# Identity matmuls in the pauses of TensorE, in a two-layer encoder trunk

**Profile.** How to read it: one execution, slowest core, us unless ns; L and a number is a source line. 1 busy time by engine, 2 the same in 40 slices (tenths; PEclk the granted TensorE clock), 3 DMA queues, 4 the chain that set the end, 5 groups by cost and what they waited for, 6 DMA issues and landing times.

```text
span 1459.0 us, 18832 instructions
## 1 busy us (share of the span) xinstructions
PE 1378.7 (94%) x6882; PEld 703.8 (48%) x6882; DVE 541.6 (37%) x1205; ACT 279.9 (19%) x555; POOL 34.5 (2%) x45
## 2 busy tenths in 40 slices
PE   5988989999999999999959888999999999999996
PEld 2435445454544544445438644554454544545443
DVE  1357353233232332323346963433223232232323
ACT  1026321111111111111123441111111111111111
POOL 2011000000000000000010000000000000000000
PEclk8999999999999999999989988999999999999998
DMA  8969974999999999999982146689999999999991
GB/s 336 376 210 323 353 283 185 391 421 421 421 422 422 422 422 422 422 422 422 421 320 88 59 173 258 248 333 407 415 413 417 409 414 418 417 408 412 415 415 51
DMA packets 82329, 510.93 MB, mean 350 GB/s; under 512 B 16958, under 2 KB 19053, under 8 KB 23657
## 3 DMA queue, kind: packets, MB, share of 16 engines
q1 hardware_dynamic: 80441, 507.81, 85.8%
q10 hardware_dynamic: 1472, 2.24, 0.4%
q0 software_dynamic: 368, 0.25, 0.2%
HBM read 507.20 MB, written 3.06 MB: 350 GB/s over the span
## 4 chain that ended last, share of the span: by engine, by line
PE 77%; DVE 6%; DMA 2%; issue 1%; ACT 0%; SPq 0%; DVEq 0%; ACTq 0%
PE bank L1691 31%; PE bank L1732 16%; PE bank L1670 9%; PE bank L1562 9%; DVE W L1997 4%; PE bank L1594 2%; PE bank L2150 2%; PE bank L1712 2%; PE bank L1700 1%; DMA ring<-in_pw_w 1%; PE bank L1637 1%; DMA W<-in_sh_w_down 1%; PE bank L2080 1%; PE bank L1703 1%; PE bank L2094 0%
## 5 line engine op out<-in xcount | busy, mean ns | idle before, releaser
L1732 PE MATMUL bank<-ring,W 128*64 128x512 f32 x1056 | 241.1, 598 | 1.2 <-DVE W L1487 1.2
L1691 PE MATMUL bank<-ring,W 128*64 128x512 f32 x1088 | 239.4, 592 | 1.9 <-DVE W L1440 0.9
L1691 PE MATMUL bank<-ring,hT 128*64 128x512 f32 x1024 | 225.2, 592 | 0.0
L1499 DVE SCALAR_TENSOR_TENSOR split<-bank,W,split 128x512 fp32r<-128x512 f32 x132 | 99.0, 750 | 192.1 <-ACT split L1311 187.5
L1472 DVE TENSOR_TENSOR W<-W,bank 128x256 f32<-128x256 f32 x66 | 41.2, 624 | 337.1 <-ACT W L1300 337.1
L1562 PE MATMUL bank<-pick,split 128*128 128x256 f32 x1088 | 162.0, 292 | 0.0
L1691 PEld LDWEIGHTS bank<-ring,W 128*64 128x64 f32 x1088 | 79.5, 137 | 155.5 <-issue 155.5
L1691 PEld LDWEIGHTS bank<-ring,hT 128*64 128x64 f32 x1024 | 73.5, 137 | 146.2 <-issue 146.2
L1670 PE MATMUL bank<-split,pickT 128*128 128x512 f32 x528 | 140.6, 408 | 3.3 <-DVE split L1499 3.3
L1562 PEld LDWEIGHTS bank<-pick,split 128*128 128x128 f32 x1088 | 138.5, 191 | 1.0 <-issue 1.0
L1311 ACT ACTIVATE split<-bank,W 128x512 fp32r<-128x512 f32 x132 | 90.7, 687 | 251.2 <-PE bank L1732 251.2
(11 more groups left out here) (273 smaller groups left out, 1016.7 us busy)
## 6 DMA issues: line engine op xcount, KB each, us to landing
ring<-in_exp_w_gate SPq DMA_DIRECT2D x132, 1024.0 KB, 11.1
ring<-in_exp_w_up SPq DMA_DIRECT2D x132, 1024.0 KB, 13.2
ring<-in_exp_w_down SPq DMA_DIRECT2D x132, 1024.0 KB, 11.4
ring<-in_ada_w SPq DMA_DIRECT2D x40, 1024.0 KB, 6.7
W<-in_ada_w SPq DMA_DIRECT2D x8, 1024.0 KB, 16.4
ring<-in_pw_w SPq DMA_DIRECT2D x4, 2048.0 KB, 14.1
ring<-in_w_in SPq DMA_DIRECT2D x4, 1952.0 KB, 13.9
ring<-in_w_out SPq DMA_DIRECT2D x1, 4096.0 KB, 16.0
```

The source lines that it names most:

```text
L1499: dve.scalar_tensor_tensor(O_lo[:, cols], banks[6 + h][:, :], gslot[:, 0:1], O_hi[:, cols].bitcast(F32), ALU.mult, ALU.subtract).then_inc( ...
L1691: last = pe.matmul(banks[4][64 * b:64 * b + 64, :], xgT[v][:, k, c0:c0 + 64], gu(slot(2 * u + b), k), start=(k == 0), stop=(k == KC - 1))
L1732: last = pe.matmul(banks[6 + h][64 * b:64 * b + 64, :], UT[:, j, 64 * b:64 * b + 64], down(slot(2 * u + b), j, h), start=(j == 0), stop=(j ...
```

**Old kernel.**

| what | value |
|---|---|
| time, median of 3 runs | 1458.91 us (1455.89 to 1460.62) |
| profiled execution, its own time | 1461.08 us |
| its span | 1459.0 us |
| TensorE (PE) busy | 1378.7 us, 94% of the span |
| VectorE (DVE) busy | 541.6 us, 37% |
| granted TensorE clock, mean | 0.973 |
| chain that ended last | PE 77%, DVE 6%, DMA 2% |

**Reference program.**

```python
def reference(x, c, ...):
    c_act = jax.nn.silu(c)
    for l in range(DEPTH):                       # 2
        mod = (c_act @ ada_w[l] + ada_b[l])[:, None, :]
        sh1, sc1, g1, sh2, sc2, g2 = jnp.split(mod, 6, axis=-1)
        h = rms_norm(x, norm1_w[l]) * (1 + sc1) + sh1
        mix = attention_mixer(h, ...) if l % 2 == 0 else conformer_conv(h, ...)
        x = x + g1 * mix
        h = rms_norm(x, norm2_w[l]) * (1 + sc2) + sh2
        x = x + g2 * moe_ffn(h, ...)
    return x

def conformer_conv(h, ...):
    a = h @ pw1_w + pw1_b
    g = a[..., :D_MODEL] * jax.nn.sigmoid(a[..., D_MODEL:])
    y = depthwise_conv(g, dw_w) + dw_b           # width 31
    y = jax.nn.silu(layer_norm(y, ln_w, ln_b))
    return y @ pw2_w + pw2_b
```

**Modification.** TensorE gets matmuls whose operands are both the 128x128 identity and whose result nobody reads, 90 in all, at nine places in its stream. They stand before waits that end pauses: between the last units of ada_w (11 and 3) and after the picking of their row (6), between the two tiles of `turn_rows` at the end of attention and of the convolution (12 each), before `turn_rows` of the first expert stage (14), after the transposes that open the convolution (6), ahead of `depthwise(6)` (14), and in the mean over the chunks (12).

```diff
-        def turn_rows(pe, s, first_bank):
+        def keep_busy(pe, bank, n):
+
+            for _ in range(n):
+                pe.matmul(bank[:, P:2 * P], ident, ident, start=True, stop=True)
+
+        def turn_rows(pe, s, first_bank, between):
             for t in range(TT):
+                if t == 1:
+                    keep_busy(pe, banks[first_bank], between)
                 wait_norm(pe, s, "xn", t + 1)
...
-                    multiply_units(pe, 3, KC, banks[7], c_rep0)
+                    multiply_units(pe, 3, 6, banks[7], c_rep0)
+                    keep_busy(pe, banks[4], 11)
+                    multiply_units(pe, 6, 7, banks[7], c_rep0)
+                    keep_busy(pe, banks[4], 3)
+                    multiply_units(pe, 7, KC, banks[7], c_rep0)
                     pe.wait_ge(row_copied, 1)
...
                     last.then_inc(picked, 1)
+                    keep_busy(pe, banks[4], 6)
...
-                    turn_rows(pe, nx, 4)
+                    turn_rows(pe, nx, 4, 12)
...
                     if nx:
                         pe.wait_ge(gated, 4)
-                        turn_rows(pe, nx, 0)
+                        keep_busy(pe, banks[7], 14)
+                        turn_rows(pe, nx, 0, 0)
...
                     last.then_inc(rows_turned, 1)
+                    keep_busy(pe, banks[6], 6)
                     pe.wait_ge(pw1_in, 64)
...
                     pw1(7)
+                    keep_busy(pe, banks[1], 14)
                     depthwise(6)
...
-                    for m in Y_ORDER[:-2]:
+                    for m in Y_ORDER[:-3]:
                         add_to_mean(m)
+                    keep_busy(pe, banks[1], 12)
+                    add_to_mean(Y_ORDER[-3])
                     depthwise(7)
...
-                    turn_rows(pe, nx, 0)
+                    turn_rows(pe, nx, 0, 12)
```

**After the run.** New time over old: 0.9951, so close to no change.

The kernel takes 1451.12 us (median of 20 runs) against 1458.28 us before (20 runs in turn with them). The ratio is 0.9951, with a 95% interval of 0.9938 to 0.9964: 7.1 us less, between 5.2 and 9.0. The profiled execution took 1450.38 us, its span is 1448.4 us.

What follows compares the result with a forecast made beforehand. TensorE was taken to bound most of the span, at half clock for some microseconds after each pause. Four gains summed to 9.8 us, less 1.5 for a wait on ada_w, about 8.4 as stated: 1450.5 us, range 1446 to 1456.

Steps and rivals of the forecast that it cites:

- The mean of the convolution: Depthwise chunk 7 behind the mean's wait takes 5.88 us against 3.66; 3.2 us lost there, of which 2 counted.
- The start of the first expert stage: Second tile's transposes and the router's 16 matmuls run slow; about 0.7 and 1.7 us back, so 2.4 us.
- The first pointwise matmuls: In the convolution, at half clock from 766.23 to about 772; 2.9 us back, VectorE's filter taps starting as much earlier.
- The projection of attention: Starts at 37.0 us and runs five microseconds at half speed; about 2.5 us back.
- The 1.5 us that the prediction held back: Taken off the sum for a wait on ada_w later in attention, whose transfers run without a gap.
- Its four gains of 9.8 us: Projection 2.5, start of first expert stage 2.4, first pointwise matmuls 2.9, depthwise chunk behind the mean's wait 2.
- The second expert stage: TensorE waits 1.80 us for the shared weights, so a faster router brings nothing there.
- The strongest way to a slower kernel: Half-clock added matmuls outlast pauses after first expert stage and in the mean by some 4 us: 1463 us; slower 0.06.

Runs made afterwards that it cites:

- the longer stream: 46 matmuls of a 1x1 corner added to the kernel before, in one place, ahead of the seventh unit of ada_w; ratio 0.9980, 2.9 us less.
- the last four groups alone: The change with only the groups inside the convolution kept (6, 14, 12 and 12 matmuls), against the kernel before; ratio 0.9982, 2.6 us less.

**Why the sum came out right though one step failed and one was missing.**

The time came out as forecast (1450.5 us predicted, 1451.12 us measured), but partly by luck: one forecast gain of 2.5 us isn't there, two were taken too large, and about 2 us come from something that the prediction didn't have. The main cause of the 7.1 us is the clock: behind three pauses that the added matmuls shorten, the work that waits runs faster, about 4.9 us in all by the traces; the rest goes with where code lies. With 1x1 matmuls in all nine places, which do nearly no work, 2.9 us of the 7.1 were left (ratio 0.9980, interval 0.9967 to 0.9994), and the mean granted clock stayed at the 0.973 to 0.979 of the kernel before, where the change had 0.982 to 0.992.

- **The mean of the convolution: right.** The prediction counted 2 us of 3.2 that it put down as lost there at half clock. From the last filter tap to the end of the mean it takes 5.51 or 5.52 us in each of the four traces with 12 full matmuls ahead and 7.20 to 8.26 us (mean 7.79) in the four without: 2.3 us (and 2.75, not 3.2, against the kernel before alone). With 1x1 matmuls in their place the clock fell, and the depthwise chunk took 5.44 us and not 3.66.
- **The start of the first expert stage: right in kind, too large.** Forecast 2.4 us. From the transposes to the shared experts' first matmul the means are 13.92 us without the matmuls between the tiles and 12.32 with: 1.6 us. The second tile's transposes are fast, but then comes a wait of about 2 us at the border of the stages, where nothing was added; the clock held behind it in two of four traces (router matmuls 1.95 us) and fell in the other two (2.86 and 3.53 us).
- **The first pointwise matmuls: right in kind, too large.** Forecast 2.9 us; from the first of them to the last filter tap the means of four traces are 85.08 us without the six matmuls behind the convolution's first transposes and 84.03 with them, so 1.05. The single values overlap (84.44 to 85.82 without, 82.69 to 84.98 with), so this size is the least sure. The clock is still at half speed for part of this stretch with the matmuls added, where they end 1 to 2 us before the weights land. With the added matmuls of the convolution alone, these six ran at half clock, 2.93 us, and the weights were there before they ended, so they delayed the stage.
- **The projection of attention: wrong.** The prediction took 2.5 us for a start at full clock. The step that failed is that this work lies on the path. Behind the projection TensorE waits for a copy that VectorE makes only after the next unit of ada_w has landed, and that landing came at 81 to 84 us in every trace, however long the projection took (38.9 to 41.7 us). With the first three groups turned into 1x1 matmuls the projection took 41.33 us, and yet the heads' first matmuls began at 84.71, against 85.33 in the change; the ratio was 0.9956, against 0.9951. A shorter projection even gives some back: the wait behind it grows (3.92 us against 1.89), the clock falls in it, and the next eight matmuls take 4.51 us and not 2.82 (2.82 us behind the two shortest of these waits in eight traces, 4.17 to 5.46 behind the other six). The 1.5 us that the prediction held back for a wait on ada_w "later in attention" pointed at the right transfers and at the wrong place. (Its four gains of 9.8 us less these 1.5 are 8.3 us, not the 8.4 that it states.)
- **The second expert stage: right.** No gain was forecast because the shared weights land late; TensorE now waits 2.64 us for them where it waited 1.80.
- **What was missing: about 2 us at the end of the first expert stage.** From the last scatter to the first pointwise matmul it takes 21.78 us in the kernel before and 19.25 to 20.04 (mean 19.73) in the six traces with something added ahead. With the added matmuls of the convolution alone, and so nothing ahead, it was 22.84, of which some 1.7 are the delay by the six slow matmuls. It isn't the work in the pauses: the kernel before, with 46 1x1 matmuls near the start and nothing else, had 20.04 us there, a ratio of 0.9980 (0.9966 to 0.9995) and an unchanged clock. TensorE's stream jumps at this place; before, two packets of code are fetched together and it waits 3.22 us, with the longer stream one is, and it waits 1.66. That the fetch makes the wait is read from this agreement; no run changed the fetch by itself.

The four sizes sum to 1.6 + 1.05 + 2.3 + 2.05 = 7.0 us, within the 5.2 to 9.0 measured; each is a difference of a few traces, so that they fit this well is luck too. Of the nine groups only three are seen to pay: the 12 at the end of attention, the 12 in the mean and, least surely, the 6 that open the convolution. The 14 ahead of the third depthwise chunk of the convolution, for instance, left 4.8 us of its pause idle, and the chunk took 5.08 to 6.34 us with them and 5.08 to 6.49 without.

The matmuls also cost more than the 0.15 to 0.23 us each that the prediction took: 12 of them took 2.84 us at full clock (0.24 each), six took 2.93 at half. The strongest way to a slower kernel, matmuls that outlast their pauses at half clock, exists in one place (these 2.93 us) but not in the sum.

**What to carry to other kernels.**

Filling a pause pays where the work right behind it ends the path: first ask of each stretch what its successor waits for, since a faster stretch ahead of a late transfer only lengthens the wait, and a longer wait can let the clock fall again. Instructions added anywhere also move the code behind them: here 46 that did next to nothing, in one place, brought a ratio of 0.9980. So compare with as many instructions that do no work, at the same places, before crediting the work. A gain of half a per cent is better read from one stretch over several traces than from two spans.

**What the runs showed of the hardware.**

**Code fetched at a jump.** At the end of the first expert stage the wait behind TensorE's jumps is 2.9 to 3.2 us when the instruction queue fetches two packets together, and 1.66 to 2.10 us when it fetches one. The end of the second expert stage shows the same pair: 3.13 and 3.31 us in the two traces where two packets came together, 1.5 to 2.2 us in the others. There the two kernels with 3.1 and 3.3 us (1x1 matmuls in all nine places, or in the first three) have as many added matmuls as the change itself, which waits 1.62 us. So the position of the code doesn't decide alone; why their fetches differ stays open. A packet holds 0.48 MB / 29, about 16.5 KB, by the profile of the kernel before. The Trainium skill, "Advanced Engine Details and Errata", section "ISA Cache", has cache lines of 16 KB, or 256 instructions; the packets' size agrees with that. The 46 matmuls of the longer stream brought 184 instructions (19016 against 18832), so by an estimate from that page they move the code by most of one such line.

**Behind the same short wait the clock falls in one trace and holds in another.** The same 2.2 us wait ahead of the heads' transposes stands in all eight traces. From the first of these transposes to the first of the probabilities' it took 12.65 us in four of them and 14.22 or 14.23 us in the other four. What was added doesn't order them: the change is among the fast, and the change with 18 more 1x1 matmuls among the slow. What does is not shown; three of the kernels, measured together, were all fast, and three others, measured together on another chip, all slow. The stretch in the kernel before:

```profile
112.00:116.00 4.00, 3.18 (x20) 1.77 (x20) 3.97 (x7) 1.63 (x2) 1.20 (x1) 0.71 1.05 258
```

and with the last four groups alone:

```profile
112.00:116.00 4.00, 3.49 (x27) 2.44 (x28) 3.97 (x7) 2.03 (x3) 0.89 (x1) 1.00 1.06 239
```

A granted clock of 0.71 there, against 1.00, goes with the 1.6 us that this stretch took longer. The Trainium skill, "TensorE: Matmul & The Clock Gate", section "What's actually happening", says that the number of slow matmuls varies from run to run of the same kernel. These eight traces are of eight kernels and can't show that; the mean granted clock of one kernel, which went from 0.982 to 0.992 over the 20 executions of the change, agrees.
